# Cross-attention: host-transposed memory, order k, q, v with q feature-major, scores and softmax inside v's pieces, no barrier, memory norm computed once

**Profile.** How to read it: one execution, slowest core, us unless ns; L and a number is a source line. 1 busy time by engine, 2 the same in 40 slices (tenths; PEclk the granted TensorE clock), 3 DMA queues, 4 the chain that set the end, 5 groups by cost and what they waited for, 6 DMA issues and landing times.

```text
span 3706.3 us, 43338 instructions
## 1 busy us (share of the span) xinstructions
PE 3527.0 (95%) x18526; PEld 3004.3 (81%) x18526; DVE 2114.4 (57%) x2180; ACT 1703.5 (46%) x1977; POOL 18.8 (1%) x34
## 2 busy tenths in 40 slices
PE   7997899999899998988999999999999799999999
PEld 6886778878777887877888888888888688888887
DVE  5467656644556766555555555567655555555454
ACT  5433454345544556444443434454745444344343
POOL 0000000000000000000000000000000000000000
PEclk9998999999999999999999999999999999999999
DMA  6544455554455433443555555554434355555554
GB/s 215 193 144 140 140 171 179 177 177 161 146 195 188 162 137 129 156 169 105 192 193 189 186 193 193 188 179 166 137 127 158 114 182 187 193 188 193 193 184 168
DMA packets 88240, 628.78 MB, mean 170 GB/s; under 512 B 9984, under 2 KB 10224, under 8 KB 13168
## 3 DMA queue, kind: packets, MB, share of 16 engines
q1 hardware_dynamic: 85104, 611.75, 48.7%
q0 software_dynamic: 2944, 14.26, 1.1%
HBM read 623.88 MB, written 2.10 MB: 169 GB/s over the span
## 4 chain that ended last, share of the span: by engine, by line
PE 85%; DVE 8%; ACT 4%; DMA 1%; issue 1%; DVEq 0%; POOL 0%; ACTq 0%; POOLq 0%
PE G L536 25%; PE G L528 13%; PE G L530 13%; PE G L529 13%; PE G L538 12%; DVE w_lo L447 3%; ACT w_hi L439 2%; PE M L796 1%; PE G L520 1%; PE G L521 1%; PE G L522 1%; PE M L1123 1%; PE M L1170 1%; PE M L1038 0%; DMA w_raw<-in_s_ssd 0%
## 5 line engine op out<-in xcount | busy, mean ns | idle before, releaser
L447 DVE TENSOR_TENSOR w_lo<-w_raw,w_hi 128x2048 fp32r<-128x2048 f32 (+1 forms) x585 | 1328.7, 2272 | 1338.2 <-ACT w_hi L439 1337.8
L439 ACT ACTIVATE w_hi<-w_raw 128x2048 fp32r<-128x2048 f32 (+1 forms) x585 | 1110.8, 1899 | 1723.8 <-PE G L538 826.7
L536 PE MATMUL G<-x_halves,w_hi 128*128 128x512 f32 x4256 | 1348.4, 398 | 26.4 <-DVE w_lo L447 14.7
L538 PEld LDWEIGHTS G<-x_halves,w_lo 128*128 128x128 f32 x4256 | 802.1, 188 | 188.9
L538 PE MATMUL G<-x_halves,w_lo 128*128 128x256 f32 x4256 | 841.9, 279 | 0.0
L528 PE MATMUL G<-w_hi,y_halves 128*128 128x512 f32 x1776 | 702.7, 396 | 40.1 <-DMA arena<-in_b_w_i 14.4
L530 PE MATMUL G<-w_hi,y_halves 128*128 128x512 f32 x1776 | 694.8, 391 | 0.0
L529 PE MATMUL G<-w_lo,y_halves 128*128 128x512 f32 x1776 | 694.7, 391 | 0.0
L536 PEld LDWEIGHTS G<-x_halves,w_hi 128*128 128x128 f32 x4256 | 652.1, 189 | 30.9 <-issue 14.7
L528 PEld LDWEIGHTS G<-w_hi,y_halves 128*128 128x128 f32 x1776 | 335.8, 189 | 112.7 <-issue 17.5
L530 PEld LDWEIGHTS G<-w_hi,y_halves 128*128 128x128 f32 x1776 | 335.5, 189 | 70.7
(11 more groups left out here) (410 smaller groups left out, 2547.2 us busy)
## 6 DMA issues: line engine op xcount, KB each, us to landing
w_raw<-in_s_up SPq DMA_DIRECT2D x176, 1024.0 KB, 4.9
w_raw<-in_s_down SPq DMA_DIRECT2D x88, 1024.0 KB, 4.9
w_raw<-in_s_ssd SPq DMA_DIRECT2D x40, 1024.0 KB, 4.9
w_raw<-in_s_hgrn SPq DMA_DIRECT2D x32, 1024.0 KB, 4.9
w_raw<-in_s_gate SPq DMA_DIRECT2D x32, 1024.0 KB, 4.8
w_raw<-in_s_mlstm SPq DMA_DIRECT2D x32, 1024.0 KB, 4.8
w_raw<-in_s_mlstm_gate SPq DMA_DIRECT2D x32, 1024.0 KB, 4.9
w_raw<-in_s_lru SPq DMA_DIRECT2D x16, 1024.0 KB, 4.9
```

Source lines behind the costliest of these rows:

```text
L439: act.activation(whi[p % SETS][:, 0:n_], raw[p % RAW][:, 0:n_], ACT.Copy).then_inc(S("hi_ready"), 1)
L447: dve.tensor_tensor(wlo[p % SETS][:, 0:n_], raw[p % RAW][:, 0:n_], whi[p % SETS][:, 0:n_].bitcast(F32), ALU.subtract).then_inc(S("lo_ready ...
L536: pe.matmul(o, hi[:, k, f], x2, start=first, stop=False, skip_group_check=True)
L538: mm = pe.matmul(o[:, 0:T], lo[:, k, f], x2[:, 0:T], start=False, stop=last, skip_group_check=True)
```

**Starting point.**

- time, median of 3 runs: 3710.47 us (3709.07 to 3712.82)
- profiled execution: 3708.12 us, its span 3706.3 us
- TensorE matmul busy: 3527.0 us, 95% of the span
- VectorE busy: 2114.4 us, 57%
- ScalarE busy: 1703.5 us, 46%
- mean granted TensorE clock: 0.982
- HBM read: 623.88 MB, 169 GB/s over the span
- chain that ended last: PE 85%, DVE 8%, ACT 4%, DMA 1%, issue 1%

**Task.**

```python
def rms_norm(x, g):
    return x * lax.rsqrt(jnp.mean(x * x, axis=-1, keepdims=True) + RMS_EPS) * g

def memory_cross_attention(h, m, w_q, w_k, w_v, q_norm_g, k_norm_g, w_o):
    q = rms_norm((h @ w_q).reshape(bsz, seq, X_HEADS, X_HEAD_DIM), q_norm_g)    # 256 tokens, 4 heads of 128
    k = rms_norm((m @ w_k).reshape(bsz, mlen, X_HEADS, X_HEAD_DIM), k_norm_g)   # 256 memory rows
    v = (m @ w_v).reshape(bsz, mlen, X_HEADS, X_HEAD_DIM)
    s = jnp.einsum('bshd,bmhd->bhsm', q, k) * (X_HEAD_DIM ** -0.5)
    p = jax.nn.softmax(s, axis=-1)
    o = jnp.einsum('bhsm,bmhd->bshd', p, v)
    return o.reshape(bsz, seq, X_INNER) @ w_o

for l in range(2):
    x = x + mixer(rms_norm(x, attn_norm_g[l]))          # SSD and causal attention, not touched
    h = rms_norm(x, xattn_norm_g[l])
    m = rms_norm(mem, mem_norm_g[l])                    # mem is the same in both layers
    x = x + memory_cross_attention(h, m, w_xq[l], w_xk[l], w_xv[l], ...)
    x = x + swiglu(rms_norm(x, ffn_norm_g[l]), ...)
```

**Change tried.** The host also lays out the memory transposed, and it is loaded in that form, scaled by the norm's gain and split into halves during the stage `out_b`. The norm's row factor is computed once, in the stage `gate0`; v takes it in its evacuation, k through the epsilon of its own norm. The order is now k, q, v. q is produced feature-major and enters the scores unscaled; its factor goes into the exponential's scale. The barrier is gone; steps of attention are hung at piece numbers counted from k's first piece (k 0 to 3, q 4 to 7, v 8 to 11, xo from 12; a half such as 6.5 is the middle of the piece that follows piece 6). The attention's own functions are those of before but for three that are new.

```diff
@@ -327,8 +329,9 @@
             plan(f"va{l}", *[("tm", "y", 12, "act", (ACT.Copy, la["v"], j)) for j in range(2)])
             plan(f"out_a{l}", *[("tm1", "y", 0, "rescol", j) for j in range(8)])
             plan(f"out_b{l}", *columns("y", "rescol", 8))
-            plan(f"xkv{l}", *[("tm", "y", 0, "act", (ACT.Copy, xa[d], 0)) for d in ("k", "v")])
-            plan(f"xq{l}", ("tm", "x", 0, "act", (ACT.Copy, xa["q"], 0)))
+            plan(f"xk{l}", ("tm", "x", 0, "act", (ACT.Copy, xa["k"], 0)))
+            plan(f"xq{l}", *[("fm", "y", 0, "xq", j) for j in range(2)])
+            plan(f"xv{l}", *[("tm1", "x", 0, "act", (ACT.Copy, xa["v"], j)) for j in range(2)])
             plan(f"xo{l}", *columns("y", "rescol"))
             for g in range(3):
                 plan(f"up{l}{g}", *[("fm", "x", 0, kind, j // 2) for j, kind in
...
@@ -355,6 +357,10 @@
             for c in plans[f"va{l}"]:
                 c.column = (lora_s[:, 1, :], "lora_scale", l + 1)
 
+            for c in plans[f"xv{l}"]:
+                c.column = (mem_rs, "mem_stats", 1)
+            plans[f"xk{l}"][0].need = {0: ("mem_lo", 8 * l + 4), 8: ("mem_lo", 8 * l + 8)}
+            plans[f"xo{l}"][0].need = {0: ("att_out", 12 * l + 10), 2: ("att_out", 12 * l + 11), 3: ("att_out", 12 * l + 12)}
             plans[f"qk{l}"][0].need = {0: ("lora_lo", 4 * l + 2)}
             plans[f"qk{l}"][3].need = {0: ("lora_lo", 4 * l + 4)}
             plans[f"out_a{l}"][0].need = {0: ("ssd_out", 2 * l + 1), 4: ("ssd_out", 2 * l + 2)}
...
@@ -700,6 +706,11 @@
                 scaled(dve, c, o)
             elif c.kind == "lora":
                 summed(dve, c, lora_in[c.arg % 2])
+            elif c.kind == "xq":
+                o = xa["q"][:, 2 * c.arg:2 * c.arg + 2, :]
+                summed(dve, c, o)
+                dve.wait_ge(free, c.c // 2 + 1)
+                dve.tensor_tensor(xa["sq"][:, 2 * c.arg:2 * c.arg + 2, :], o, o, ALU.mult).then_inc(S("xq_squared"), 1)
             elif c.kind == "zgate":
                 summed(dve, c, z_in[c.arg % 2])
                 scaled(dve, c, z_in[c.arg % 2])
...
@@ -1071,6 +1061,23 @@
                 ins = dve.tensor_scalar(pp, pp, nmax[:, h % 2, t:t + 1], None, ALU.mult)
             ins.then_inc(S("att_probs"), 1)
 
+        def xatt_max_dve(dve, h):
+            dve.wait_ge(S("att_scores"), n(dve, "att_scores"))
+            link(dve, dve.tensor_reduce(nmax[:, h % 2, :], M[:, 2 + h % 2, :].rearrange("p (t s) -> p t s", s=T), X, ALU.max))
+            dve.scalar_tensor_tensor(nmax2[:, h % 2, :], nmax[:, h % 2, :], -1.0, g6[:, 2 * h:2 * h + 2], ALU.mult, ALU.mult
+                                     ).then_inc(S("att_max"), 1)
+
+        def xatt_inverse_dve(dve, h):
+            dve.wait_ge(S("att_exp"), n(dve, "att_exp"))
+            dve.reciprocal(nmax[:, h % 2, :], psumr[:, h % 2, :]).then_inc(S("att_inverse"), 1)
+
+        def xatt_probs_act(act, h):
+            act.wait_ge(S("att_inverse"), n(act, "att_inverse"))
+            for t in range(NT):
+                pp = xa["p"][h % 2][:, T * t:T * t + T]
+                ins = act.activation(pp, pp, ACT.Copy, scale=nmax[:, h % 2, t:t + 1])
+            ins.then_inc(S("att_probs"), 1)
+
         def att_turn_pe(pe, h, p, causal, l):
             pe.wait_ge(S("att_probs"), n(pe, "att_probs"))
             for _, _, c, ct in blocks(causal):
...
@@ -1353,25 +1360,64 @@
                 layer_at(pe, l, 34 + s, lambda s=s: step(s))
             layer_at(pe, l, 46, close)
 
...
+        def xatt_pe(pe, l):
+            done = 12 * l + 8
+
+            def turn_keys():
+                ready(pe)
+                pe.wait_ge(S("att_out"), done)
+                pe.wait_ge(S("xk_scaled"), l + 1)
+                for h in range(4):
+                    for t in range(NT):
+                        mm = pe.transpose(M[:, h // 2, (2 * (h % 2) + t) * P:(2 * (h % 2) + t + 1) * P],
+                                          xa["k"][:, t, h * P:h * P + P], ident[:, :])
+                mm.then_inc(S("xk_turned"), 1)
+
+            def column_sums(j):
+                if j == 0:
+                    pe.wait_ge(S("xk_out"), l + 1)
+                pe.wait_ge(S("xq_squared"), 2 * l + j + 1)
+                for i in range(4):
+                    h, t = 2 * j + i // 2, i % 2
+                    mm = pe.matmul(M[:, j, i:i + 1], xa["sq"][:, h, t * P:t * P + P], one[:, 0:1], start=True, stop=True,
+                                   skip_group_check=True)
+                mm.then_inc(S("xq_cols"), 1)
+
+            def scores(h):
                 for t in range(NT):
...
+                    mm = pe.matmul(M[:, 2 + h % 2, T * t:T * t + T], xa["q"][:, h, t * P:t * P + P], xa["kT"][:, h, :],
+                                   start=t == 0, stop=True, skip_group_check=True)
+                mm.then_inc(S("att_scores"), 1)
+
+            def turn(h):
+                if h == 1:
+                    pe.wait_ge(S("xq_colsread"), 2 * l + 2)
+                if h >= 2:
+                    pe.wait_ge(S("att_pt"), done + h - 1)
+                att_turn_pe(pe, h, xa["p"], False, l)
+
+            def values(h):
+                c = plans[f"xv{l}"][h // 2]
+                pe.wait_ge(S(f"set_free{c.slot}"), c.c // 2 + 1)
+                att_values_pe(pe, h, xa["pt"], lambda h, s: xa["v"][:, s, h * P:h * P + P], False, l)
+
+            def close():
+                n(pe, "att_out", 4)
+                pe.wait_ge(S("att_out"), done + 4)
+
+            at = lambda idx, *steps: [at_piece(pe, first_piece[f"xk{l}"] + idx, f) for f in steps]
+            at(5, turn_keys)
+            at(6, lambda: column_sums(0))
+            at(6.5, lambda: scores(0))
+            at(7, lambda: scores(1))
+            at(8, lambda: turn(0), lambda: column_sums(1))
+            at(8.5, lambda: scores(2))
+            at(9, lambda: turn(1), lambda: scores(3))
+            at(10, lambda: turn(2))
+            at(10.5, lambda: values(0), lambda: values(1))
+            at(11, lambda: turn(3))
+            at(11.5, lambda: values(2), lambda: values(3))
+            at(13, close)
 
 
         def prep_act(act):
...
@@ -1609,22 +1655,51 @@
             for s in range(11):
                 layer_at(act, l, 34 + s, lambda s=s: step(s))
 
+        def mem_hi(act, l, i):
+            if i == 0:
+                act.wait_ge(S("mem_loaded"), 32 * l + 32)
+            for b in (2 * i, 2 * i + 1):
+                ins = act.activation(xh[:, b, :], mem_parts[b // 8][:, b % 8, :], ACT.Copy, scale=pc(f"mem{l}", b))
+            ins.then_inc(S("mem_hi"), 1)
+
         def xatt_act(act, l):
...
+
+            def key_roots():
+                c = plans[f"xk{l}"][0]
+                act.wait_ge(S(f"set_free{c.slot}"), c.c // 2 + 1)
+                for t in range(NT):
+                    for h in range(4):
+                        ins = act.activation(k_junk[:, 4 * t + h, :], xa["k"][:, t, h * P:h * P + P], ACT.Square,
+                                             accum_out=ss[:, 4 * t + h:4 * t + h + 1])
+                link(act, ins)
+                act.wait_ge(S("mem_stats"), 1)
+                for t in range(NT):
+                    ins = act.activation(t0[:, 4 * t:4 * t + 4], ss[:, 4 * t:4 * t + 4], ACT.Sqrt, bias=mem_w[:, t:t + 1],
+                                         scale=1.0 / P)
+                ins.then_inc(S("xk_rooted"), 1)
+
+            def query_roots(j):
+                act.wait_ge(S("xq_colsread"), 2 * l + j + 1)
+                act.activation(t2[:, 4 * j:4 * j + 4], t1[:, 4 * j:4 * j + 4], ACT.Sqrt, bias=epst[:, 0:1], scale=1.0 / P
+                               ).then_inc(S("xq_rooted"), 1)
+
+            def softmax(h):
+                att_scores_act(act, h, xa["p"], False, lambda t, h: g6[:, 2 * h + t:2 * h + t + 1])
+                xatt_probs_act(act, h)
+
+            at = lambda idx, *steps: [at_piece(act, first_piece[f"xk{l}"] + idx, f) for f in steps]
+            for i in range(8):
+                at(i - 8, lambda i=i: mem_hi(act, l, i))
+            at(4, key_roots)
+            at(6, lambda: query_roots(0))
+            at(7, lambda: softmax(0))
+            at(7.5, lambda: softmax(1))
+            at(8, lambda: query_roots(1), lambda: att_turn_act(act, 0, xa["pt"], False, l))
+            at(9, lambda: att_turn_act(act, 1, xa["pt"], False, l), lambda: softmax(2), lambda: softmax(3))
+            at(10, lambda: att_values_act(act, 0, 0, l), lambda: att_turn_act(act, 2, xa["pt"], False, l),
+               lambda: att_values_act(act, 1, 0, l))
+            at(11, lambda: att_turn_act(act, 3, xa["pt"], False, l))
+            at(11.5, lambda: att_values_act(act, 2, 0, l), lambda: att_values_act(act, 3, 0, l))
 
 
         def prep_dve(dve):
...
@@ -2065,32 +2140,61 @@
             for s in range(11):
                 layer_at(dve, l, 34 + s, lambda s=s: step(s))
 
+        def mem_low(dve, l, i):
+            dve.wait_ge(S("mem_hi"), 8 * l + i + 1)
+            for b in (2 * i, 2 * i + 1):
```

(138 more changed lines are left out.)

19 lines of the change are left out of this document (removed).

**Effect.** Faster: a run takes 1.4% less time than it did.

The changed kernel takes 3658.39 us (median of 4 runs, 3656.13 to 3663.32) against 3711.3 us before: ratio 0.9861, 95% interval 0.9848 to 0.9873, 52.9 us less. Run again beside later experiments it took 3656.94 us against 3709.42, ratio 0.9858 (0.9843 to 0.9873).

The account below looks back on a forecast made before the run. TensorE was taken as the bound: 45.9 us per layer of non-projection work, 16.8 added back, net 29.1, 58 for both layers, less 1 for the memory's squares: 3710.5 - 57 = 3653 us, range 3640 to 3670.

Parts of the forecast that it names:

- 35.3 us of gap: Per layer, from the last matmul of k and v to the output projection's first: 35.3 us without projection work, to be removed.
- 6.8 us ahead of k: From q's last projection matmul to k's first: 6.8 us for the memory norm and its first diagonal matmuls, to be removed.
- 3.8 us of memory matmuls inside k's pieces: The other half of the memory's diagonal matmuls, inside k's pieces: 3.8 us per layer, removed outright.
- The strongest way to slower: In all twelve pieces, in-order waits expose a weight split, 50 us per layer against 29 gained, about 3753 us; slower: 0.02.
- Products, transposes and column sums: Attention work staying on TensorE per layer: scores and values 7.2 us, 24 transposes 2.6, column sums 0.8.
- The forms of q and v: v's 256-column form and q's feature-major form cost about 1.7 us more than 512-column pieces.
- the exposed end: Values of heads 2 and 3 inside the first output piece, with copy, subtraction and evacuation exposed: 2.5 us.
- Breaks in the stream: Breaks in TensorE's weight stream from the inserted steps: about 1 us per layer.
- a late softmax: Allowance per layer for softmax results arriving late among the projection pieces: 1 us.
- the danger: Order of ScalarE's and VectorE's steps, not their load: a softmax step waiting on TensorE delays the next weight split, stopping TensorE.
- split, copy and memory work: Sign that ScalarE and VectorE have room: with this work they were busy 3.87 and 4.53 of 10 us between pieces.
- the memory's squares: Squares for the memory norm, now done once in the gate stage: 1 us taken off the gain.

**Why the prediction was right, and where it was off.**

**The main cause.** TensorE sets the end. The stage of cross-attention is taken here from its first projection matmul to the first transposes of the residual inside the output projection. In each of two layers it had 46.0 us in which TensorE did no projection. The change takes those away and puts 21.5 back: 24.5 us per layer, 49.1 in all, of 52.9 measured (3711.3 to 3658.4 us). Undone step by step, the largest part is hiding scores, softmax and values inside the weight pieces: with these steps alone put behind v's last piece the stage took 110.6 instead of 98.7 us, 11.9 of the 24.5, and the kernel took 3682.7 us. The barrier added 3.0 to 3.7 us more, the preparation of q and k behind it 1.7 to 4.9, and the memory path with the new order is the remaining 3.9 to 7.9 us. The last two depend on whether the clock had recovered when the output projection began. No run put back the memory path or the order alone; their share is what the other steps leave.

**Right: what bounds the kernel and what goes.** The forecast was 3653 us (3640 to 3670), 57 us faster. It said that 35.3 us of gap, 6.8 us ahead of k and 3.8 us of memory matmuls inside k's pieces lie on the path, 45.9 us per layer. The traces give 46.0: the stage was 123.2 us long, of which twelve pieces at 5.44 us each, two pieces of the output projection at 11.0 together and one group of transposes at 0.8 are kept. The strongest way to slower, weight splits held up by waiting steps, did not occur: no wait of TensorE in the stage was for a split.

**Right in sum: the work put back.** Products, transposes and column sums were taken as 10.6 us per layer and measure about 10.3. Within that the products were taken too high (7.2, measured 6.3) and the column sums too low (0.8, measured 1.6: two groups). The forms of q and v were taken as 1.7 and cost 1.8.

**Off: the exposed end, to the forecast's luck.** The copy, subtraction and evacuation around the last values were taken as 2.5 us exposed, and almost nothing of them shows. The output projection's first two pieces took 13.45 us with the values of heads 2 and 3 inside, against 11.03 without, and 2.06 of the difference are the products themselves, counted above. VectorE had the first heads' halves ready 0.7 us before the output projection began, and v's last evacuation ran during its first twelve matmuls. Breaks in the stream were taken as 1 and cost about 2.5, which is what the other terms leave of the 21.5.

**Off: one term, waits inside the pieces.** The forecast allowed 1 us per layer for a late softmax. It measured 6.9: four waits of 3.9 us together (0.93, 1.02, 1.28 and 0.68), and 3.0 us of slow clock. This term alone is larger than the 4.6 us by which a layer's gain fell short (29.1 forecast, 24.5 measured). The forecast named the danger, the order of the steps and not their load, but priced it only as a way to a slower kernel, and in the other direction: it feared that a softmax step would delay a weight split, and here a split delays the softmax. ScalarE and then VectorE in order of time show how it happens:

```profile
1635.64 1.91 ACT L445 ACTIVATE w_hi<-w_raw 128x2048 fp32r<-128x2048 f32 x1 [2.70 <-PE G L544]
1637.57 1.28 ACT L1051 ACT_TABLE_LOAD   x1
1640.78 0.56 ACT L1051 ACTIVATE arena<-M,small 128x256 f32<-128x256 f32 x1 [1.93 <-DVE small L1067]
...
1642.22 0.91 ACT L1078 ACTIVATE arena<-arena,small 128x256 f32<-128x256 f32 x2 [0.23 <-DVE small L1072]
1643.03 0.57 ACT L599 ACTIVATE other_half<-G 128x512 f32<-128x512 f32 x1
```

```profile
1637.66 2.29 DVE L453 TENSOR_TENSOR w_lo<-w_raw,w_hi 128x2048 fp32r<-128x2048 f32 x1 [4.30 <-ACT w_hi L445]
1639.87 0.68 DVE L1066 TENSOR_REDUCE small<-M 128x2 f32<-128x512 f32 x1
...
1644.36 0.69 DVE L713 TENSOR_TENSOR arena<-arena 128x512 f32<-128x512 f32 x1
```

q's second half was complete on TensorE at 1635.5 us, but its copy (the last row of ScalarE) stands behind head 0's softmax in ScalarE's order. The softmax waits 1.93 us for its maximum (L1066), because VectorE has a weight split first; head 0's scores had been there since 1632.8, while VectorE sat idle for 4.30 us until ScalarE had made the high half for that split. So the probabilities are late by 1.02 us, and then the squares of q's second half by 1.28 more. ScalarE was busy 5.33 of 9 us there and VectorE 4.65: a busy share would not have found it. Nor did the forecast's row for "split, copy and memory work", 3.87 and 4.53 of 10 us, measure the load of this stage: in the trace it holds two weight splits and the end of a copy, and no memory work. The load of the exponential's table takes 1.28 us. The Trainium skill, page "ScalarE: Activation LUTs", section "What ACT_TABLE_LOAD costs", gives about 1283 ns for it; the trace agrees.

**Off: what those waits do to the clock.** The forecast priced all work at full clock. After the two waits the granted clock stood at 0.50 for 6.4 us; 24 matmuls of 256 columns took 5.04 instead of 2.95 us and the eight column sums 1.73 instead of 0.81. With only the column sums placed half a piece later the waits were spread out, summed to 4.1 us, and the clock stayed at 1.0: the stage took 95.9 instead of 98.7 us. So of the shortfall 2.8 us per layer are the clock, by experiment; how much of the remaining waits can go was not tried. The Trainium skill, page "TensorE: Matmul & The Clock Gate", section "A second HAM failure mode: psum-queue depth-cycling", tells of a kernel in which repeated small idle times between groups of matmuls make the clock go up and down. This trace agrees in part: the clock fell behind two waits of 1.02 and 1.28 us, but once per stage, and came back within 6.4 us.

**Off, small: the memory's squares.** 1 us was put on them, once, in the gate stage. The traces show about 0.1 us there: from the transposes of the residual at 489 us of the span to those at 702 us, TensorE took 212.6 us before and 212.7 after.

**Luck in the total.** By its stages alone the forecast was 9 us too high: 58 us for both layers, 49.1 measured. The medians came closer, 57 forecast and 52.9 measured, because they hold 3.8 us from outside the stages that nobody forecast and that stay unexplained.

**What to carry to other kernels.**

When an exposed chain is moved into a stream of matmuls, price both sides in the stretch itself: here it cost 27.4 us exposed and 15.5 us hidden, so hiding gave less than half of its length. Of the 15.5 us, 7.9 are products and transposes, which no order removes, and about 6 are waits and slow clock made by the order on the helper engines. The trace suggests, and no run tried it, that an evacuation that the next products need should not stand behind a softmax that itself waits. Where two short waits of TensorE fall close together, try to move one of them; their sum stayed the same here and the stage was 2.8 us shorter.

**What the runs showed that was not expected.**

The clock fell after two waits of 1.02 and 1.28 us with 0.7 us of matmuls between them, and after one of 2.39 us, but not after waits of 0.94, 1.02, 1.17 and 1.01 us that stood apart. In the kernel before it stayed at 1.0 through waits of 1.25, 0.39, 1.61 and 0.93 us with 1.5 to 2.5 us of matmuls between them, and through two of 1.59 and 1.23 us with 3.8 us between them. So the length of a wait alone does not tell whether the clock falls. After an exposed chain it may or may not be back: the same instructions in the same kernel began the output projection at 0.79 in one layer and at 1.0 in the other, 2.9 us apart, and the kernel before had started it at 1.0 after its gap. So a gap's price is its length plus up to 2.9 us that appear in the matmuls behind it, where no wait is shown.
